# Two stacks of transformer blocks on one core: VectorE and ScalarE wait for the last but one of their own instructions

## The chip, the cores and the metric

The kernel runs on one core of a Trainium2 chip. The metric is the device time of one execution in microseconds, as the median of several runs. Each engine of the core has its own queue of instructions: TensorE (PE) multiplies matrices into PSUM, VectorE (DVE) and ScalarE (ACT) do the elementwise work, GpSimd (POOL) does almost nothing here, and SyncE (SP) issues the loads of weights. Engines are ordered against each other, and here also against themselves, by semaphores.

## The reference, cut to what matters

A sequence of 256 tokens of width 1024 goes through two stacks of two layers each, all in fp32.

```python
# first stack, layer by layer
h = x * (1 + sc_m) + sh_m                      # modulation by a projection of c
u, q, k, v, g_out, a_low = split(h @ w_in)
y = concat(s5(u), gla(q, k, v, g_out, a_low)) @ w_out
x = layer_norm(ALPHA * x + (1 + gt_m) * y)
h = x * (1 + sc_f) + sh_f
f = swiglu(h) if layer == 0 else moe(h)        # 8 experts, the best 2 of a token
x = layer_norm(ALPHA * x + (1 + gt_f) * f)
# second stack, layer by layer
p = split(rms_norm(x) @ w_in2)
x = x + concat(diff_attention(p), stick_breaking(p), latent_attention(p)) @ w_out2
x = x + memory_attention(rms_norm(x), mem)
x = x + square(relu(rms_norm(x) @ w_ff1)) @ w_ff2
```

`s5` is a complex linear recurrence with 32 groups of 64 states, `gla` a gated linear attention with four heads. The change alters nothing of what is computed.

## The kernel before

The tokens lie as two tiles of 128 partitions. Weights come from HBM in loads of 1 MB into a ring of five slots, `RG`; the order of the loads is fixed, and SyncE issues each when its slot is free. Most weights are multiplied at fp32 accuracy by three matmuls in the reduced format fp32r: ScalarE copies a part of a load into `WH` (`his`, the high part), VectorE subtracts it and writes the rest into `WL` (`los`, the low part), and TensorE adds high x high, high x low and low x high. In the mixture of experts one such split handles 2048 columns, elsewhere mostly 1024, and a third pair of buffers lies in `MW`. The same split is made of the activations (`HTR`, `ATR`).

The program has these stages in order: a "start" in which the modulation, the first projection and the setup of the recurrence's matrices are interleaved; for each layer of the first stack the two mixers, the output projection with its layer norm, and the dense feed-forward or the experts; then for each layer of the second stack the three attentions, the memory attention and a feed-forward block. Within "start", the mixers, the outputs and the second stack, an order written out by hand (`ORDERS`, one string for each stage and engine) interleaves strands of work on each engine. TensorE's queue also holds filler matmuls on constants (`idle`, `pe_warm`), a fixed number of them at fixed places.

Each engine is driven by an object of class `Engine`. `did` issues an instruction; on all engines but TensorE it first calls `order`, which lets the new instruction wait until the engine's previous one, `prev`, has ended. For that the previous instruction raises the engine's own semaphore (`own`), if it raises no other already (`told`). `wait` leaves a wait out when an equal or later value of the same semaphore has been waited for before (`known`). A wait for another engine's work is given ahead of the call by `wait_ge`. The helpers `tt`, `ts`, `stt`, `red`, `cp`, `rcp`, `scan` and `act` (lines 170 to 208 of the profile) all go through `did`, so the profile names these helpers' lines: L171 is `tt`, L207 `act`, L128 the wait, L150 a DMA's issue. TensorE has `ordered = False`: its instructions don't wait for each other.

Of the kernel before, what the change touches and what calls it, by code (L numbers as in the profile page):

```python
# [115 lines left out]
class Engine:  # L116
# [297 lines left out]
def build(nc, w):  # L414
    ctx = ExitStack()
    with ctx:
# [225 lines left out]
        def v_mod(v, i):  # L642
# [11 lines left out]
            v.ts(MC[:, a_ + 8:a_ + 16], MC[:, a_ + 8:a_ + 16], 1.0, None, ADD)  # L654
# [22 lines left out]
        def v_sums(v, i):  # L677
            g = i // 4
            v.wait_ge(sums_in, 3)
            for k in (i % 4 * 2, i % 4 * 2 + 1):  # L680
                ld = W.of["sums", i, k][0]
                v.wait_ge(W.landed[ld.slot], ld.use)
                for m, at in enumerate(SUMS_AT[g]):
                    x = v.stt(at, ld.dst[:, m, :], sm(24 + k, 1), at, MUL, ADD)
# [35 lines left out]
        def v_ln_cols(v, l, gain, bias, isc):  # L720
            c = 48 * l + 8 * isc
            s, b = MC[:, c:c + 8], MC[:, c - 8:c]
            v.tt(sm(304, 8), LNC[:, bias:bias + 8], s, MUL)
            v.tt(b, b, sm(304, 8), ADD)
# [22 lines left out]
        def v_h_mod(v, r, l, isc, then=lambda: None):  # L747
            def scaled(q):
                v.wait_ge(hm_pe, r, f"q{q}")
                for k in range(2):  # L750
                    c = 48 * l + 8 * isc + 2 * q + k
                    x = v.ts(H[:, q % 2, k * 256:(k + 1) * 256], PS[:, HM_BANKS[r][q], k * 256:(k + 1) * 256], MC[:, c:c + 1],
# [53 lines left out]
        def v_project(v, key, blocks, PR, ahead, between=lambda j: None, scale=1.0):  # L806
            for j, (c0, nb) in enumerate(blocks):
# [6 lines left out]
                v.ts(PR[:, 1, c0:c0 + nb], PS[:, 5 if j % 2 == 0 else 7, 0:nb], scale, None, MUL).then_inc(proj_v)  # L814
# [8 lines left out]
        def v_root(v, st, src, scale, eps, n):  # L823
            return v.ts(ST[:, st:st + n], src, scale, eps, MUL, ADD)
# [4 lines left out]
        def v_rsqrt(v, dst, st, n):  # L829
            m, t = ST[:, st:st + n], ST[:, st + 64:st + 64 + n]  # L830
            v.rcp(dst, t)
            v.tt(t, dst, m, MUL)
            v.stt(t, t, -0.5, dst, MUL, MUL)
            return v.stt(dst, t, 1.5, dst, ADD, MUL)

        def v_rms_sum(v, x, n, scr, st):

            r = sm(st, 2 * n)
            v.tt(scr, x, x, MUL)
            v.red(r.rearrange("p (t n) -> p t n", t=2), scr, ADD)  # L840
            return r

        def v_rms_scale(v, x, r, n, dd, gain):
            v.tt(x, x, r.rearrange("p (t n) -> p t n", t=2).unsqueeze(3).broadcast_to([128, 2, n, dd]), MUL)
            return v.tt(x, x, gain.unsqueeze(1).broadcast_to([128, 2, n, dd]), MUL)
# [101 lines left out]
        def v_gla(v, l):  # L947
# [12 lines left out]
            v.tt(tA, tA, tB, SUB)  # L960
            v.ts(tA, tA, 1.0 / 16.0, None, MUL)
            one = COL[:, 1:2].broadcast_to([128, 64])
            for c in range(2):
                for ch in range(4):
                    x = v.scan(bT[:, c, ch * 64:(ch + 1) * 64], one, tA[:, c, ch * 64:(ch + 1) * 64])
# [7 lines left out]
            v.tt(T3, B3[:, :, 63:64].broadcast_to([128, 8, 64]), B3, SUB).then_inc(gla_v, "kd")  # L973
            yield
            v.wait_ge(gla_a, l, "ekd")
            v.tt(tA, kT, tA, MUL).then_inc(gla_v, "kdT")
# [17 lines left out]
            for c in range(2):  # L994
# [27 lines left out]
                for i in range(4):  # L1022
                    yield
                    v.wait_ge(gla_pe, l, f"sc{c}{i}")
                    v.tt(SMX[:, 0:512], PS[:, 1, :], KC[:, K_MASK:K_MASK + 512], MUL)
# [7 lines left out]
                    v.red(SR[:, i % 2], SMX.rearrange("p (l i) -> p i l", l=7), ADD).then_inc(gla_v, f"SR{c}{i}")  # L1033
# [8 lines left out]
            for t in range(2):  # L1042
                yield
                v.wait_ge(gla_a, l, f"silu{t}")
                v.tt(H[:, t, 512:1024], H[:, t, 512:1024], GSC[:, t].rearrange("p h n -> p (h n)"), MUL)

        def a_gla(a, l):
# [3 lines left out]
            a.act(tB, tB, ACT.Exp, scale=-1.0)  # L1051
            a.act(tB, tB, ACT.Ln, bias=1.0).then_inc(gla_a, "ln")
# [8 lines left out]
            a.act(tA, tA, ACT.Exp).then_inc(gla_a, "ekd")  # L1061
# [74 lines left out]
        def v_angle(v, o, a, k):  # L1136
            v.ts(k, a, 1.0 / (2.0 * math.pi), MAGIC, MUL, ADD)
            v.ts(k, k, MAGIC, None, SUB)
            v.stt(o, k, -C1, a, MUL, ADD)
            v.stt(o, k, -C2, o, MUL, ADD)  # L1140
            return v.ts(o, o, PI_IN, -PI_IN, MIN, MAX)


        def v_s5_rows(v):
# [11 lines left out]
            v.ts(pr(29), pr(8), 4.0, None, MUL)  # L1156
# [3 lines left out]
            v.tt(pr(15), pr(15), pr(16), ADD)  # L1160
            v.rcp(pr(15), pr(15))
# [3 lines left out]
            v.rcp(pr(5), pr(5))  # L1165
            v.stt(pr(6), pr(4), 1.0, pr(5), ADD, MUL)
            v.stt(pr(7), pr(4), 2.0, pr(5), MUL, MUL)
            v.tt(pr(26), pr(6), pr(6), MUL)
            v.tt(pr(26), pr(26), pr(26), MUL)
# [3 lines left out]
            v.ts(pr(12), pr(12), -2.0, None, MUL)  # L1173
            v.ts(pr(13), pr(12), 1.0, None, ADD)
            v.tt(pr(13), pr(13), pr(7), MUL)
            v.tt(pr(13), pr(13), pr(12), ADD)
# [4 lines left out]
            v.tt(pr(16), pr(16), pr(17), ADD)  # L1181
            v.tt(pr(16), pr(16), pr(15), MUL)
            v.tt(pr(17), pr(14), pr(0), MUL)
            v.tt(pr(18), pr(13), pr(1), MUL)
            v.tt(pr(17), pr(17), pr(18), SUB)
            v.tt(pr(17), pr(17), pr(15), MUL)
            v.ts(pr(19), pr(13), 1.0, None, ADD)

            def times(re, im, a, b):
                v.tt(pr(re), pr(a[0]), pr(b[0]), MUL)  # L1190
                v.tt(pr(18), pr(a[1]), pr(b[1]), MUL)
                v.tt(pr(re), pr(re), pr(18), SUB)
                v.tt(pr(im), pr(a[0]), pr(b[1]), MUL)
                v.tt(pr(18), pr(a[1]), pr(b[0]), MUL)
                return v.tt(pr(im), pr(im), pr(18), ADD)
# [113 lines left out]
        def v_s5_in(v, l):  # L1309
# [7 lines left out]
            for k in range(4):  # L1317
                dst = XBS[l][(k + 1) % 2]
                a_, b_ = (P_CR, P_CI) if k == 0 else AB[0]
                v.tt(dst[:, 0], src[:, 0], col(l, a_, 16), MUL)  # L1320
                v.tt(XT, src[:, 1], col(l, b_, 16), MUL)
                v.tt(dst[:, 0], dst[:, 0], XT, SUB)
                v.tt(dst[:, 1], src[:, 1], col(l, a_, 16), MUL)
                v.tt(XT, src[:, 0], col(l, b_, 16), MUL)
                v.tt(dst[:, 1], dst[:, 1], XT, ADD)
# [14 lines left out]
        def v_s5_out(v, l):  # L1340

            ct = [CT[:, z].rearrange("p (i h) -> p i h", i=16) for z in range(2)]
            for s in range(4):
                a_, b_ = AB[s]
                v.tt(CTT[0], ct[0], col(l, a_, 32), MUL)
                v.tt(CTT[1], ct[1], col(l, b_, 32), MUL)
                v.tt(CWS[l][:, 0, :, s, :], CTT[0], CTT[1], ADD)
                if l == 0:
                    yield
                v.tt(CTT[0], ct[1], col(l, a_, 32), MUL)  # L1350
                v.tt(CTT[1], ct[0], col(l, b_, 32), MUL)
                v.tt(CWS[l][:, 1, :, s, :], CTT[0], CTT[1], SUB)
# [13 lines left out]
            v.ms(RT[:, :, :, 0:1], 0.0).then_inc(sw_v, "decay")  # L1366
# [53 lines left out]
        def v_s5(v, l):  # L1420
# [17 lines left out]
            v.tt(G3, G3, G4, SUB)  # L1438
# [5 lines left out]
            v.tt(G1, G1, G3, SUB).then_inc(s5_v, "Hr")  # L1444
            v.tt(G3, COF, G4, MUL)
            v.tt(G2, SIF, G2, MUL)
            v.tt(G3, G3, G2, ADD).then_inc(s5_v, "Hi")
# [4 lines left out]
            for i in range(2):  # L1452
# [5 lines left out]
                v.tt(w1, w1, y, MUL).then_inc(s5_v, f"g{i}")  # L1458
# [6 lines left out]
        def a_s5(a, l):  # L1465
# [9 lines left out]
            a.act(COF, COF, ACT.Sin, bias=COL[:, 0:1], scale=-1.0)  # L1475
# [178 lines left out]
        def v_ln_sum(v, gt, t, h):  # L1654
            c = slice(h * 512, (h + 1) * 512)
            v.tt(H[:, t, c], PS[:, 2 * t + h, :], gt[:, c], MUL)
            v.stt(X[:, t, c], X[:, t, c], ALPHA, H[:, t, c], MUL, ADD)
            v.bn(BNS[:, t, 6 * h:6 * h + 6], X[:, t, c])

        def v_ln_var(v, t):  # L1660
            v.ag(BNM[:, t], BNS[:, t])
            v_root(v, t, BNM[:, t, 1:2], 1.0, 1e-5, 1).then_inc(ln_v, f"var{t}")

        def v_ln_scale(v, r, t, src):
            v.wait_ge(ln_a, r, f"root{t}")
            v_rsqrt(v, SS_LN[:, t:t + 1], t, 1)
            v.ts(X[:, t], src[:, t], BNM[:, t, 0:1], SS_LN[:, t:t + 1], SUB, MUL).then_inc(ln_v, f"n{t}")
# [15 lines left out]
        def v_ln_rest(v, r, to):  # L1683

            v.wait_ge(ln_in, 2 * r + 2)
            for t in range(2):
                v.tt(to[:, t], X[:, t], GAIN, MUL)
                yield
                x = v.tt(to[:, t], to[:, t], BIAS_LN, ADD)
# [240 lines left out]
        def v_second_in(v):  # L1930
# [3 lines left out]
            v.stt(G_DA, G_DA, 0.125, sm(658, 2), MUL, MUL)  # L1934
# [29 lines left out]
        def v_router(v):  # L1964
            one8 = COL[:, 1:2].broadcast_to([128, 8])
            lg, mx, gt_, eq, cs, ex = (AR[:, 8528 + i * 8:8536 + i * 8] for i in range(6))
            for t in range(2):
                v.wait_ge(rt_pe, 0, f"logits{t}")
                v.tt(lg, PS[:, t, 0:8], RB, ADD)
                v.top8(mx, lg)  # L1970
                v.ts(gt_, lg, mx[:, 1:2], None, ALU.is_gt)
                v.ts(eq, lg, mx[:, 1:2], None, ALU.is_equal)
                v.scan(cs, one8, eq)
                v.red(sm(280, 1), gt_, ADD)
                v.ts(cs, cs, sm(280, 1), 2.0, ADD, ALU.is_le)
                v.tt(eq, eq, cs, MUL)
                v.tt(gt_, gt_, eq, ADD)
# [3 lines left out]
                v.ts(sm(281, 1), sm(281, 1), 1.0, None, ADD)  # L1981
                v.rcp(sm(281, 1), sm(281, 1))
# [3 lines left out]
                v.tt(gt_, gt_, ex, MUL)  # L1986
                v.ts(CW[:, :, t], gt_, sm(281, 1), None, MUL)
            v.wait_ge(rt_pe, 0, "ranks")
            for t in range(2):
                v.ts(RK[:, :, t], PS[:, 2, t * 8:t * 8 + 8], 1.0, None, ADD)  # L1990
                v.tt(RK[:, :, t], RK[:, :, t], SEL[:, t, :], MUL)
# [1662 lines left out]
```

## Time and profile before

| | |
|---|---|
| median of 3 runs | 2759.44 us (2758.56 to 2762.29) |
| time of the profiled execution, its span | 2762.29 us, 2762.3 us |
| TensorE busy | 2515.9 us, 91% |
| VectorE busy | 2080.6 us, 75%, 2252 instructions |
| ScalarE busy | 1462.3 us, 53%, 1534 instructions |
| DMA | 598 MB, mean 217 GB/s |

The span runs from the first to the last instruction of the profiled execution; it is the slowest of the three runs. Busy time of TensorE includes modelled ends of matmuls. The chain of waits is followed back from the last instruction: at each step to what released it, or to the instruction in front of it on its engine; "issue" in it is time in which an engine waited for nothing that the profile shows, and a name with q, as DVEq, is an instruction that the engine's queue handles by itself, such as a wait.

### The profile page before, as it was taken

What the parts mean: (1) busy time and instruction counts of PE and PEld (TensorE: products, weight loads), DVE (VectorE), ACT (ScalarE), POOL (GpSimd) and SP (SyncE); (2) the same over time, 40 slices, a digit from 0 to 9 for tenths busy, and PEclk for the clock granted to TensorE, in tenths of its full rate; (3) what the DMA queues carried; (4) which work ended last, traced back from release to release, by engine and by line L of the source; (5) the groups of instructions that cost most, each with busy time, mean ns of one, the idle gap of its engine ahead of it and who ended that gap; (6) DMA issues with size and microseconds to landing.
All of it is one profiled execution on the core that took longest, in us unless ns stands there. A gap on an engine that the chain in (4) does not pass through costs nothing.

```text
span 2762.3 us, 32433 instructions
## 1 busy us (share of the span) xinstructions
PE 2515.9 (91%) x12361; PEld 2014.9 (73%) x12361; DVE 2080.6 (75%) x2252; ACT 1462.3 (53%) x1534; POOL 18.0 (1%) x29
## 2 busy tenths in 40 slices
PE   7998799977876999999999999999888999978998
PEld 3646577766455888888888888876777887868787
DVE  7886886676775898989898998996766554875554
ACT  2413333433143777777777777764545444544543
POOL 0000000000100000000000000000000000000000
PEclk9997899999887999999999999999999999988999
DMA  8461257743142999999999999995213553503452
GB/s 285 142 191 40 98 206 275 251 157 122 63 153 74 370 354 361 349 355 362 356 361 375 361 361 359 354 345 170 89 47 107 179 187 102 183 1 107 138 183 92
DMA packets 274342, 598.12 MB, mean 217 GB/s; under 512 B 28721, under 2 KB 37247, under 8 KB 273025
## 3 DMA queue, kind: packets, MB, share of 16 engines
q1 hardware_dynamic: 252144, 580.30, 59.1%
q10 hardware_dynamic: 22034, 15.67, 2.0%
q8 instruction: 99, 1.62, 0.2%
q14 instruction: 65, 0.53, 0.1%
HBM read 594.87 MB, written 1.06 MB: 216 GB/s over the span
## 4 chain that ended last, share of the span: by engine, by line
PE 68%; DVE 24%; ACT 4%; issue 2%; DMA 1%; ACTq 1%; DVEq 0%; POOLq 0%
PE PS L215 65%; DVE WL L171 5%; PE PS L237 3%; DVE AR L171 2%; ACT WH L207 2%; DVE MOD L171 2%; DVE WF L171 1%; DVE MW L171 1%; DVE HF L171 1%; DVE H L171 1%; DVE SMALL L182 1%; DVE HTR L171 1%; DVE X L171 1%; DVE H L176 1%; ACT AR L207 1%
## 5 line engine op out<-in xcount | busy, mean ns | idle before, releaser
L171 DVE TENSOR_TENSOR WL<-RG,WH 128x1024 fp32r<-128x1024 f32 (+1 forms) x558 | 919.4, 1648 | 359.6 <-ACT WH L207 325.8
L207 ACT ACTIVATE WH<-RG 128x1024 fp32r<-128x1024 f32 (+1 forms) x558 | 781.8, 1401 | 615.8 <-PE PS L215 562.5
L215 PE MATMUL PS<-WH,HTR 128*128 128x512 f32 (+2 forms) x2856 | 834.3, 390 | 40.5 <-DVE HTR L171 14.2
L215 PEld LDWEIGHTS PS<-WH,HTR 128*128 128x128 f32 x2856 | 538.7, 190 | 153.7 <-DVE HTR L171 15.6
L215 PE MATMUL PS<-WL,HTR 128*128 128x512 f32 (+2 forms) x1428 | 497.1, 387 | 1.0 <-DVE WL L171 0.9
L215 PE MATMUL PS<-WH,ATR 128*128 128x512 f32 x1624 | 455.5, 392 | 17.8 <-DVE WL L171 9.8
L215 PEld LDWEIGHTS PS<-WH,ATR 128*128 128x128 f32 x1624 | 304.7, 189 | 82.3 <-DVE WL L171 16.3
L215 PE MATMUL PS<-MW,HTR 128*128 128x512 f32 x1332 | 330.1, 395 | 1.2 <-DVE MW L171 0.7
L215 PEld LDWEIGHTS PS<-WL,HTR 128*128 128x128 f32 x1428 | 271.5, 190 | 54.8 <-DVE WL L171 2.0
L215 PEld LDWEIGHTS PS<-MW,HTR 128*128 128x128 f32 x1332 | 244.5, 188 | 55.6 <-DVE MW L171 6.8
L171 DVE TENSOR_TENSOR MW<-RG,MW 128x2048 fp32r<-128x2048 f32 x112 | 256.8, 2293 | 12.0 <-DVE ATR L171 0.5
L215 PE MATMUL PS<-WL,ATR 128*128 128x512 f32 x812 | 263.8, 391 | 0.0
L207 ACT ACTIVATE MW<-RG 128x2048 fp32r<-128x2048 f32 x112 | 215.1, 1920 | 69.9 <-PE PS L215 67.4
L215 PEld LDWEIGHTS PS<-WL,ATR 128*128 128x128 f32 x812 | 153.2, 189 | 31.8
L237 PE MATMUL PS<-KC,AR 128*128 128x128 f32 (+2 forms) x744 | 112.4, 283 | 35.0 <-DVE AR L171 11.4
L237 PEld LDWEIGHTS PS<-KC,AR 128*128 128x128 f32 (+2 forms) x744 | 91.6, 147 | 58.2 <-DVE AR L171 13.8
L207 ACT ACTIVATE AR<-PS,SMALL 128x128 f32<-128x128 f32 (+2 forms) x146 | 77.5, 531 | 61.4 <-PE PS L215 43.7
L207 ACT ACTIVATE AR<-PS 128x512 f32<-128x512 f32 (+2 forms) x110 | 63.3, 575 | 84.1 <-PE PS L215 37.6
L215 PE MATMUL PS<-RG,CZ 128*4 128x512 f32 x192 | 91.1, 628 | 9.9 <-DMA RG<-in_mod_w 9.9
L215 PE MATMUL PS<-KC 128*128 128x128 f32 x686 | 88.5, 285 | 0.0
L215 PEld LDWEIGHTS PS<-KC 128*128 128x128 f32 x686 | 85.8, 201 | 1.5 <-issue 0.7
L171 DVE TENSOR_TENSOR ATR<-PS,ATR 128x512 fp32r<-128x512 f32 x102 | 70.6, 692 | 12.0 <-ACT ATR L207 1.8
(230 smaller groups left out, 2013.6 us busy)
## 6 DMA issues: line engine op xcount, KB each, us to landing
RG<-in_moe_w_gate SPq DMA_DIRECT2D x112, 1024.0 KB, 5.7
RG<-in_moe_w_up SPq DMA_DIRECT2D x112, 1024.0 KB, 6.0
RG<-in_moe_w_down SPq DMA_DIRECT2D x112, 1024.0 KB, 6.2
RG<-in_w_ff SPq DMA_DIRECT2D x64, 1024.0 KB, 5.1
RG<-in_mod_w SPq DMA_DIRECT2D x48, 1024.0 KB, 5.2
RG<-in_w_in SPq DMA_DIRECT2D x34, 1024.0 KB, 5.9
RG<-in_w_out SPq DMA_DIRECT2D x16, 1024.0 KB, 5.1
RG<-in_ffn_w_gate SPq DMA_DIRECT2D x14, 1024.0 KB, 5.2
```

What stands on the lines that cost most here:

```text
L171: return self.did(lambda: self.e.tensor_tensor(o, a, b, op))
L176: return self.did(lambda: self.e.tensor_scalar(o, a, s1, s2, op0, op1))
L182: return self.did(lambda: self.e.tensor_reduce(out=o, in_=a, op=op, axis=AX.X))
L207: return self.did(lambda: self.e.activation(o, a, f, bias=bias, scale=scale))
L215: return self.did(lambda: self.e.matmul(o, l, r, start=start, stop=stop))
L237: return self.did(lambda: self.e.transpose(o, a, perm))
```

## The change

`order` now waits for the last but one instruction, `before`, unless the attribute `last` was read ahead of the call: `v.last.tt(...)` waits for the last one, as every call did. The previous instruction still raises a semaphore in each case. The issue of a DMA always waits for the last one.

```diff
     def __init__(self, e, own, end):
         self.e, self.own, self.end, self.ends = e, own, end, 0
-        self.prev, self.known = None, {}
+        self.prev, self.before, self.strict, self.known = None, None, False, {}
...
+    @property
+    def last(self):
+
+        self.strict = True
+        return self
+
     def order(self):
-        if self.prev is not None:
-            if self.prev.told is None:
-                self.prev.then_inc(self.own)
-            self.wait(*self.prev.told)
+
+        if self.prev is not None and self.prev.told is None:
+            self.prev.then_inc(self.own)
+        need = self.prev if self.strict else self.before
+        self.strict = False
+        if need is not None:
+            self.wait(*need.told)
 
     def did(self, make):
         if self.ordered:
             self.order()
-        self.prev = Ins(make() if self.e is not None else None, self)
+        self.prev, self.before = Ins(make() if self.e is not None else None, self), self.prev
         return self.prev
 
     def dma(self, dst, src):
         if self.ordered:
-            self.order()
+            self.last.order()
```

Some 115 lines of the program are marked, where an instruction reads or overwrites what the one in front of it works on. Of VectorE's 2252 instructions 688 come from marked lines, of ScalarE's 24. Two examples:

```diff
         def v_rsqrt(v, dst, st, n):
             m, t = ST[:, st:st + n], ST[:, st + 64:st + 64 + n]
-            v.rcp(dst, t)
-            v.tt(t, dst, m, MUL)
-            v.stt(t, t, -0.5, dst, MUL, MUL)
-            return v.stt(dst, t, 1.5, dst, ADD, MUL)
+            v.last.rcp(dst, t)
+            v.last.tt(t, dst, m, MUL)
+            v.last.stt(t, t, -0.5, dst, MUL, MUL)
+            return v.last.stt(dst, t, 1.5, dst, ADD, MUL)
...
             v.tt(g4[0], CO, VZ[:, :, :, 0, :], MUL)
             v.tt(g4[1], SI, VZ[:, :, :, 1, :], MUL)
-            v.tt(G1, G1, G2, ADD)
+            v.last.tt(G1, G1, G2, ADD)
```

The splits of the weights (`his`, `los`) and most evictions of PSUM are not marked. The rest of the diff is more marks of this kind, and `overflow` keeps `before` beside `prev`.

## Rows read from the trace of the kernel before

**Rows 1.** The page: span, busy time, chain by engine

```profile
span 2762.3 us, 32433 instructions
PE 2515.9 (91%) x12361; PEld 2014.9 (73%) x12361; DVE 2080.6 (75%) x2252; ACT 1462.3 (53%) x1534; POOL 18.0 (1%) x29
...
PE 68%; DVE 24%; ACT 4%; issue 2%; DMA 1%; ACTq 1%; DVEq 0%; POOLq 0%
```

**Rows 2.** Busy time (count) in three stretches; then clock, DMA share, GB/s

```profile
0.00:870.00 870.00, 711.55 (x3626) 523.70 (x3627) 633.25 (x912) 276.65 (x343) 18.04 (x29) 0.89 0.47 159
870.00:1865.00 995.00, 984.60 (x4540) 812.69 (x4539) 898.57 (x526) 759.79 (x547) 0.00 (x0) 1.00 0.96 353
1865.00:2762.30 897.30, 819.78 (x4199) 678.50 (x4197) 548.77 (x814) 425.82 (x644) 0.00 (x0) 0.96 0.37 122
```

**Rows 3.** Chain of waits among the experts: start us, us, what

```profile
1225.38 16.36 PE PS L215 x72
1241.73 0.44 PE PS L237 x4
```

**Rows 4.** Chain of waits in the start, VectorE behind itself

```profile
85.93 0.70 DVE MOD L171
86.64 0.02 issue
86.66 0.70 DVE MOD L171
...
88.88 0.03 issue
88.91 0.02 DVEq L128
88.93 0.04 issue
88.98 1.24 DVE WL L171
```

**Rows 5.** Chain of waits, first and last unmarked VectorE piece counted

```profile
16.46 0.29 DVE AR L171
...
2757.17 0.69 DVE X L171
```

**Rows 6.** Chain of waits, first and last unmarked ScalarE piece counted

```profile
134.57 0.62 ACT H L207
...
2565.27 0.48 ACT HTR L207
```

**Rows 7.** ScalarE in order of time: start us, us, line, operation

```profile
1989.61 0.37 ACT L208 ACTIVATE HF<-PS,SMALL 128x128 f32<-128x128 f32 x1
1989.87 0.19 ACT L208 ACTIVATION_READ_ACCUMULATOR HF<-PS,SMALL 128x1 f32 x1
1990.10 0.37 ACT L208 ACTIVATE HF<-PS,SMALL 128x128 f32<-128x128 f32 x1
```

**Rows 8.** Groups by shape: busy us, mean ns; idle before, releasers

```profile
L171 DVE TENSOR_TENSOR WL<-RG,WH 128x2048 fp32r<-128x2048 f32 x224 | 513.5, 2292 | 56.0 <-ACT WH L207 37.3 <-DVE HTR L171 0.5
L171 DVE TENSOR_TENSOR ATR<-PS,ATR 128x512 fp32r<-128x512 f32 x102 | 70.6, 692 | 12.0 <-ACT ATR L207 1.8
L207 ACT ACTIVATE WH<-RG 128x2048 fp32r<-128x2048 f32 x224 | 430.2, 1921 | 145.1 <-PE PS L215 130.7 <-issue 1.5 <-DMA RG<-in_moe_w_up 0.8
L207 ACT ACTIVATE WH<-RG 128x1024 fp32r<-128x1024 f32 x324 | 343.7, 1061 | 458.9 <-PE PS L215 420.4 <-POOLq L159 16.4 <-DMA RG<-in_ffn_w_down 13.9
```

**Rows 9.** Busy time in short stretches; the sum is of six

```profile
sum 120.00, PE 119.85 PEld 78.06 DVE 99.89 ACT 49.43 POOL 4.34; mean PE 19.98 PEld 13.01 DVE 16.65 ACT 8.24 POOL 0.72
...
680.00:700.00 20.00, 0.66 (x2) 0.28 (x2) 19.38 (x15) 0.84 (x2) 0.00 (x0) 0.50 0.20 56
1123.00:1247.00 124.00, 123.92 (x576) 102.58 (x575) 113.63 (x68) 95.62 (x70) 0.00 (x0) 1.00 0.97 356
```

**Rows 10.** The page: filler matmuls on constants

```profile
L215 PE MATMUL PS<-KC 128*128 128x128 f32 x686 | 88.5, 285 | 0.0
```

More of the change, by code:

```diff
@@ L751, in scaled @@
                     c = 48 * l + 8 * isc + 2 * q + k
-                    x = v.ts(H[:, q % 2, k * 256:(k + 1) * 256], PS[:, HM_BANKS[r][q], k * 256:(k + 1) * 256], MC[:, c:c + 1],
+                    x = (v.last if k == 0 and q >= 2 else v).ts(H[:, q % 2, k * 256:(k + 1) * 256], PS[:, HM_BANKS[r][q], k * 256:(k + 1) * 256], MC[:, c:c + 1],
                              MC[:, c - 8:c - 7], MUL, ADD)
@@ L813, in v_project @@
                 v.wait_ge(W.used, parts[-1].i + 1)
-                v.ts(PR[:, 1, c0:c0 + nb], PS[:, 5 if j % 2 == 0 else 7, 0:nb], scale, None, MUL).then_inc(proj_v)
+                v.last.ts(PR[:, 1, c0:c0 + nb], PS[:, 5 if j % 2 == 0 else 7, 0:nb], scale, None, MUL).then_inc(proj_v)
                 between(j)
@@ L823, in v_root @@
         def v_root(v, st, src, scale, eps, n):
-            return v.ts(ST[:, st:st + n], src, scale, eps, MUL, ADD)
+            return v.last.ts(ST[:, st:st + n], src, scale, eps, MUL, ADD)
         def a_root(a, st, n):
@@ L964, in v_gla @@
                 for ch in range(4):
-                    x = v.scan(bT[:, c, ch * 64:(ch + 1) * 64], one, tA[:, c, ch * 64:(ch + 1) * 64])
+                    x = v.last.scan(bT[:, c, ch * 64:(ch + 1) * 64], one, tA[:, c, ch * 64:(ch + 1) * 64])
             x.then_inc(gla_v, "bT")
@@ L1050, in a_gla @@
             a.act(tB, tA, ACT.Abs)
-            a.act(tB, tB, ACT.Exp, scale=-1.0)
-            a.act(tB, tB, ACT.Ln, bias=1.0).then_inc(gla_a, "ln")
+            a.last.act(tB, tB, ACT.Exp, scale=-1.0)
+            a.last.act(tB, tB, ACT.Ln, bias=1.0).then_inc(gla_a, "ln")
             yield
@@ L1136, in v_angle @@
         def v_angle(v, o, a, k):
[L1137 to L1141, printed above, removed]
+            v.last.ts(k, a, 1.0 / (2.0 * math.pi), MAGIC, MUL, ADD)
+            v.last.ts(k, k, MAGIC, None, SUB)
+            v.last.stt(o, k, -C1, a, MUL, ADD)
+            v.last.stt(o, k, -C2, o, MUL, ADD)
+            return v.last.ts(o, o, PI_IN, -PI_IN, MIN, MAX)
         def v_s5_rows(v):
@@ L1155, in v_s5_rows @@
             yield
-            v.ts(pr(29), pr(8), 4.0, None, MUL)
+            v.last.ts(pr(29), pr(8), 4.0, None, MUL)
             v_angle(v, pr(27), pr(29), pr(9))
@@ L1159, in v_s5_rows @@
             v.tt(pr(16), pr(1), pr(1), MUL)
-            v.tt(pr(15), pr(15), pr(16), ADD)
-            v.rcp(pr(15), pr(15))
+            v.last.tt(pr(15), pr(15), pr(16), ADD)
+            v.last.rcp(pr(15), pr(15))
             yield
@@ L1172, in v_s5_rows @@
             v.tt(pr(12), pr(11), pr(11), MUL)
[L1173 to L1176, printed above, removed]
+            v.last.ts(pr(12), pr(12), -2.0, None, MUL)
+            v.last.ts(pr(13), pr(12), 1.0, None, ADD)
+            v.last.tt(pr(13), pr(13), pr(7), MUL)
+            v.last.tt(pr(13), pr(13), pr(12), ADD)
             v.tt(pr(14), pr(6), pr(10), MUL)
@@ L1365, in v_s5_out @@
             v.cp(RT, byjq(P_R))
-            v.ms(RT[:, :, :, 0:1], 0.0).then_inc(sw_v, "decay")
+            v.last.ms(RT[:, :, :, 0:1], 0.0).then_inc(sw_v, "decay")
         def pe_s5(pe, l):
@@ L1457, in v_s5 @@
                 v.ts(w1, w1, 0.044715, 1.0, MUL, ADD)
-                v.tt(w1, w1, y, MUL).then_inc(s5_v, f"g{i}")
+                v.last.tt(w1, w1, y, MUL).then_inc(s5_v, f"g{i}")
             for i in range(2):
@@ L1474, in a_s5 @@
             a.act(COF, SIF, ACT.Abs)
-            a.act(COF, COF, ACT.Sin, bias=COL[:, 0:1], scale=-1.0)
+            a.last.act(COF, COF, ACT.Sin, bias=COL[:, 0:1], scale=-1.0)
             a.act(SIF, SIF, ACT.Sin).then_inc(s5_a, "phases")
@@ L1688, in v_ln_rest @@
                 yield
-                x = v.tt(to[:, t], to[:, t], BIAS_LN, ADD)
+                x = v.last.tt(to[:, t], to[:, t], BIAS_LN, ADD)
                 if t:
@@ L1933, in v_second_in @@
             v.cp(sm(592, 74), PS[:, 4, 0:74])
-            v.stt(G_DA, G_DA, 0.125, sm(658, 2), MUL, MUL)
+            v.last.stt(G_DA, G_DA, 0.125, sm(658, 2), MUL, MUL)
             yield
@@ L2349, in inside @@
                     eng.wait_ge(end, count)
-                kept = eng.own, eng.prev, eng.known, eng.end, eng.ends
-                eng.own, eng.prev, eng.known, eng.end, eng.ends = oown.get(key), None, dict(eng.known), OENDS.get(key), 0
+                kept = eng.own, eng.prev, eng.before, eng.known, eng.end, eng.ends
+                eng.own, eng.prev, eng.before, eng.known, eng.end, eng.ends = oown.get(key), None, None, dict(eng.known), OENDS.get(key), 0
                 program()
@@ L2356, in inside @@
                     eng.wait_ge(end, 1)
-                eng.own, eng.prev, eng.known, eng.end, eng.ends = kept
+                eng.own, eng.prev, eng.before, eng.known, eng.end, eng.ends = kept
             if eng.e is None:
@@ L2734, in v_diff @@
             v.tt(lsc, lp[:, :, 0, :], lp[:, :, 1, :], MUL)
-            v.red(LAM, lsc, ADD).then_inc(da_v, "lam")
+            v.last.red(LAM, lsc, ADD).then_inc(da_v, "lam")
             yield
@@ L2770, in v_diff @@
                 v.rcp(s2, s2)
-                v.stt(s2, s2, LAM[:, 0:1], s1, MUL, MUL)
+                v.last.stt(s2, s2, LAM[:, 0:1], s1, MUL, MUL)
                 for h in range(4):
@@ L3039, in a_stick @@
                 x.then_inc(sb_a, f"z{t}")
-                a.act(lg, Z[:, :, 0:wdt], ACT.Abs)
-                a.act(lg, lg, ACT.Exp, scale=-1.0)
-                a.act(lg, lg, ACT.Ln, bias=1.0).then_inc(sb_a, f"l{t}")
+                a.last.act(lg, Z[:, :, 0:wdt], ACT.Abs)
+                a.last.act(lg, lg, ACT.Exp, scale=-1.0)
+                a.last.act(lg, lg, ACT.Ln, bias=1.0).then_inc(sb_a, f"l{t}")
                 yield
@@ L3158, in v_latent @@
             v.tt(s4[3], x1, si, MUL)
-            v.tt(x1, s4[0], s4[1], SUB)
+            v.last.tt(x1, s4[0], s4[1], SUB)
             v.tt(x2, s4[2], s4[3], ADD).then_inc(la_v, "qk")
```

164 lines of the change are left out of this document (82 added, 82 removed).

## The prediction, made before the changed kernel ran

> **What bounds the kernel now.** I read the page first [rows 1]. TensorE is busy in 91% of 2762.3 us, and the chain of waits that ended last lies on it for 68%; VectorE has 24% of the chain and ScalarE 4%. The change touches only VectorE and ScalarE, so the question is where those 24% and 4% lie and how much of them is an instruction standing behind its own predecessor.
>
> The table by stretches [rows 2] splits the span in three. The middle, 870 to 1865 us, holds the mixture of experts: TensorE is busy for 984.6 of 995 us at a granted clock of 1.00. VectorE is busy for 898.6 us there, but the chain of a steady piece is TensorE alone: 72 matmuls in 16.36 us, four transposes in 0.44 us, and again [rows 3]. Before it TensorE is idle for 870 - 711.6 = 158 us, behind it for 897.3 - 819.8 = 78 us. What faster engines beside it can give back lies in these 236 us and in the 10 us of the middle.
>
> The chain in order of time shows what a hand-over from VectorE to itself costs now [rows 4]. Where an instruction waits only for its predecessor, 0.02 to 0.03 us of "issue" stand between them (the multiplications into MOD). Where it also waits for another engine, the wait for its own predecessor is an instruction of the queue, which comes after that predecessor's end: 0.03 + 0.02 + 0.04 = about 0.09 to 0.10 us (the rows marked DVEq L128).
>
> **The change, step by step.** `order` made every instruction wait for `self.prev`. Now it waits for `self.before`, the one ahead of that, unless the call is written `v.last` or `a.last`; DMA issues stay strict. No arithmetic, transfer or order on an engine changes, and no wait is added: the semaphores are raised by the same instructions. An unmarked instruction after a marked one even finds its wait already made. Three prices are to be settled: the gap, an overlap, and how many places of the chain have either.
>
> *The gap.* I followed the chain back and set its pieces beside the calls of the program. On VectorE 410 pieces outside the middle stretch follow another VectorE piece directly and come from a call that the diff does not mark; the first and last stand in [rows 5]. The gaps before them sum to 31.1 us, 0.076 us each. On ScalarE there are 52, with 2.8 us between them, not counting two places (8.6 and 0.4 us) where a table load or a DMA issue stands in between; first and last are in [rows 6]. Marked pieces keep their gaps.
>
> *The overlap.* An instruction that does not wait for its predecessor's end may begin while that one still writes. VectorE has no such pair in this trace, since every one waits. ScalarE has: an activation with an accumulator is followed by a read of the accumulator with no wait between. In [rows 7] the activation begins at 1989.61 and lasts 0.37, so ends at 1989.98, and the read begins at 1989.87, 0.11 us earlier; the next, waiting, activation begins 0.04 us behind the read's end. All 80 such reads of the trace begin 0.09 to 0.10 us ahead of the end (rounded figures make it 0.11 here). I take 0.10 us for ScalarE. For VectorE I scale. Its fixed part is what is left of an instruction when the elements are taken off: 2292 ns at 2048 elements and 692 at 512 give 1.042 ns an element and 0.159 us fixed; ScalarE's 1921 at 2048 and 1061 at 1024 give 0.840 ns and 0.201 us [rows 8]. ScalarE overlaps 0.10 of 0.201, half. Half of 0.159 is 0.080 us, an estimate; the bounds are nothing and the whole 0.159 us. I take the middle because the only unwaited row of this chip gives half.
>
> *The sum ahead of losses.* VectorE: 410 x (0.076 + 0.080) = 64.0 us. ScalarE: 2.8 + 52 x 0.10 = 8.0 us. Bounds: without any overlap on VectorE 31.1 + 8.0 = 39 us, with the whole fixed part 410 x 0.235 + 8.0 = 104 us.
>
> *What takes it back.* Where the chain runs over VectorE while TensorE is also full, the next thing to end late is TensorE. In six stretches of 20 us outside the middle (from 80, 160, 180, 1900, 1940 and 2000 us) TensorE is busy for 119.9 of 120 us though the chain there is mostly VectorE's (the sum row of [rows 9]); 79 of the 410 pieces lie in them. I count these at nothing: 331 x 0.156 = 51.6, with ScalarE 59.6 us. Elsewhere I count three quarters, 45 us. The quarter is a choice: TensorE's filler matmuls on constants (686, 88.5 us busy [rows 10]) are of fixed number and stood in waits that now shrink, and after each shortened stretch another engine's wait or a landing becomes the last to end. A half would make it 30, the whole 60.
>
> *The middle stretch.* VectorE gains most time here by count (526 instructions), but it is covered by TensorE. One expert takes 124 us, in which TensorE is busy for 123.92 [rows 9]; the cover is complete but for the 10.4 us in which TensorE is idle over the whole stretch [rows 2]. I take 4 us of them, bounds 0 and 10. If TensorE were not the cover, the DMA engines would be next: they are busy for 0.96 of the stretch, so 0.04 x 995 = 40 us is the most that could be gained there.
>
> Sum: 45 + 4 = 49 us off the profiled execution's 2762.3 us (span and time agree to a tenth here) gives 2713.3. That execution lies 2.9 us above the median of 2759.4, so on the scale of the median: 2710.5, said as 2711 us. 287 of the 410 pieces lie before 870 us, seven tenths: about 31 us come off before the experts, 4 in them, 14 behind.
>
> **The rivals.**
>
> *Only the gap goes.* VectorE starts nothing before its predecessor has written all, and only the semaphore's way is saved. For it: no row shows a VectorE overlap. Against it: ScalarE's row shows one on a sister engine. Price: 331 x 0.076 = 25.1, with ScalarE's 8.0 it is 33, three quarters 25, with 1 in the middle 26: 2733 us.
>
> *VectorE gains nothing.* If VectorE cannot take up an instruction until the last has drained, waited for or not, and the gap is that time, then a removed wait leaves the start where it was. Against it: the gap has two sizes, 0.02 to 0.03 and 0.09 to 0.10, by the kind of wait [rows 4], so at least the larger is the wait's own. For it: the small gap, 0.02 us, may be nothing but the engine's turn-round. Only ScalarE's 8.0 us would remain, three quarters of it 6, half of it 4: 2753 to 2755 us, on the edge of what can be told from no change. The Trainium skill has this as a rule in "VectorE: DVE Perf Modes", section "The DRAIN you can't avoid": chaining operations without semaphores does not skip the pipeline's flush, and eight copies took as long with a semaphore after each as with one at the end. By that rule the sum for VectorE would be zero; no run here shows it so far, and the two sizes of gap speak against it.
>
> *Everything counts.* The whole 0.159 us overlaps, and no other engine is near: 104 + 10 = 114 us gained, 2645 us. Against it are the stretches in which TensorE is full [rows 9].
>
> *Slower, through TensorE's clock.* The granted clock falls where TensorE has been idle: it is 0.50 from 680 to 700 us, the lower of its two levels (1.2 of 2.4 GHz), where TensorE worked for 0.66 of 20 us [rows 9]. Between the stages the work arrives in bursts, and the filler matmuls were set beside waits of the old length. If shorter VectorE steps put the idle pieces so that the clock falls at the start of a stretch that TensorE bounds, each microsecond at the lower level loses half. To eat 49 us takes 98 us at the lower level, to be slower by 5.5 us 109 us. One such fall at the start of the experts' stretch that lasted 120 us would give 2759 - 49 + 60 = 2770 us. Against it: less waiting makes TensorE's idle time smaller, not larger, and its long stretches stand at 1.00 now.
>
> **How the numbers follow.** A measurement of this kernel tells a difference from none at about 0.2%, 5.5 us. Chances: the forecast 0.67, with a range of its own from 2680 (all pieces count at the middle price, 72 + 8 in the middle) to 2730 (a half of 59.6, nothing in the middle). Only the gap 0.13, at 2733. VectorE gains nothing 0.08, of which 0.03 falls beyond 0.2% and 0.05 within. Everything counts 0.06. Slower 0.06. So faster 0.67 + 0.13 + 0.03 + 0.06 = 0.89, same 0.05, slower 0.06. Range for 8 in 10: 2670 to 2746 us. Its upper end takes in the rival that saves only the gap with half its gain lost (2759 - 13 = 2746); its lower end is the forecast with VectorE's overlap two fifths larger (0.11 us, 410 x 0.187 + 8 = 85, with 4 in the middle 89: 2670). Left out are the empty gain (0.08), the slower case (0.06) and the farther part of "everything counts" (some 0.04).
>
> **What would show it.** In the changed profile, unmarked VectorE instructions in a row should begin some 0.08 us before the end of the one in front (the splits into WL at 1 us and 2 us, the products into MOD), and unmarked activations some 0.10 us; marked ones should keep 0.02 to 0.10 us behind it. If VectorE's instructions touch without overlapping, it is the gap alone; if they keep the gaps of [rows 4], it is the second rival. The stretch of the experts should stay within 985 to 995 us, VectorE's chain share should fall from 24% to about 22%, and the first 870 us should shrink by some 31 us. The prediction is wrong if the overlap is there and the stretches do not shrink (TensorE or a transfer took over), or if the mean clock falls below 0.951 by a few hundredths.

## The result, and the profile after

The changed kernel takes **2680.66 us** (median of 5 runs, 2679.93 to 2684.01) against 2759.44 us (2758.56 to 2764.82) for the kernel before: a ratio of 0.9716, 95% interval 0.9699 to 0.9734, so 78.8 us less. The forecast was 2711 us, 49 less; the range 2670 to 2746 holds the result.

The page of the changed kernel (its span, the busy time of each engine, and below the dots the chain's shares) answers to [rows 1]:

```profile
span 2678.1 us, 32291 instructions
PE 2479.7 (93%) x12361; PEld 1998.7 (75%) x12361; DVE 1986.8 (74%) x2252; ACT 1394.3 (52%) x1534; POOL 20.2 (1%) x29
...
PE 82%; DVE 10%; issue 3%; ACT 2%; DMA 2%; ACTq 0%; DVEq 0%; POOLq 0%
```

TensorE, VectorE, ScalarE and GpSimd have as many counted instructions as before. The chain has moved: VectorE held 24% of it and holds 10%, TensorE went from 68% to 82%. The three stretches of [rows 2], cut at the same TensorE instructions (columns as there):

```profile
0.00:823.00 823.00, 694.84 (x3620) 516.45 (x3621) 595.65 (x912) 263.52 (x343) 20.21 (x29) 0.91 0.50 168
823.00:1807.00 984.00, 977.97 (x4547) 813.51 (x4546) 870.19 (x526) 733.85 (x548) 0.00 (x0) 1.00 0.97 356
1807.00:2678.10 871.10, 806.91 (x4199) 668.78 (x4197) 520.97 (x814) 396.98 (x644) 0.00 (x0) 0.97 0.37 126
```

The cuts are given to a microsecond; by the starts themselves (823.8 and 1807.0 us) the first stretch is 46 us shorter, the second 12 and the third 26. Together these are the 84 us between the two profiled executions, 2762.3 - 2678.1. The granted clock rose from 0.89 to 0.91 in the first and from 0.96 to 0.97 in the third, over the whole span from 0.951 to 0.964.

**The overlap is there.** VectorE in order of time in the changed kernel (start, duration, line, operation). The code of these lines is the setup of the recurrence: product, product, difference (marked), product, product, sum (marked).

```profile
188.54 0.42 DVE L180 TENSOR_TENSOR AR<-AR,PC 128x256 f32<-128x256 f32 x1
188.89 0.42 DVE L180 TENSOR_TENSOR BLK<-AR,PC 128x256 f32<-128x256 f32 x1
189.34 0.43 DVE L180 TENSOR_TENSOR AR<-AR,BLK 128x256 f32<-128x256 f32 x1
189.68 0.42 DVE L180 TENSOR_TENSOR AR<-AR,PC 128x256 f32<-128x256 f32 x1
190.01 0.42 DVE L180 TENSOR_TENSOR BLK<-AR,PC 128x256 f32<-128x256 f32 x1
```

The first ends at 188.96 and the second, unmarked, starts at 188.89, 0.07 us earlier. The difference, marked, starts at 189.34, 0.03 us behind the second's end (189.31). The next two, unmarked, start 0.09 us ahead of the end in front (189.77 and 190.10). I set all VectorE instructions of the two traces side by side in their order. Of the unmarked pairs that adjoin in both, leaving out 24 that the last section treats, 973 of 1012 overlap; the median start is 0.082 us *before* the predecessor's end. Before the change 917 unmarked pairs with a second wait stood 0.104 us behind it, 307 with one wait 0.035 us. Marked pairs kept their gaps, 0.034 and 0.105 us. ScalarE shows the same (start, duration, line, operation):

```profile
1922.42 0.45 ACT L216 ACTIVATE WF<-PS 128x128 f32<-128x128 f32 x2
1922.79 0.59 ACT L216 ACTIVATE HF<-PS 96x512 f32<-96x512 f32 x1
1923.29 0.43 ACT L216 ACTIVATE WF<-PS 128x128 f32<-128x128 f32 x2
```

The second starts 0.08 us before the first's end, the third 0.09 us before the second's. Over 647 adjoining activations the median is 0.099 us before the end; it was 0.092 us behind it.

**Where the time came off**, by the start of the same TensorE instruction in both traces (my own count; times of before, us):

| stretch of before | before | after | gain | clock before, after |
|---|---|---|---|---|
| 0 to 207 | 197.1 | 184.4 | 12.8 | 0.95, 0.98 |
| 207 to 240 | 33.0 | 25.0 | 8.0 | 0.74, 1.00 |
| 240 to 700 | 460.0 | 445.9 | 14.1 | 0.90, 0.91 |
| 700 to 870 | 170.1 | 158.8 | 11.3 | 0.82, 0.83 |
| 870 to 1865 (experts) | 995.0 | 983.2 | 11.8 | 1.00, 1.00 |
| 1865 to 2522 | 657.2 | 638.2 | 19.1 | 0.96, 0.97 |
| 2522 to 2566 | 43.8 | 36.1 | 7.7 | 0.82, 1.00 |
| 2566 to 2755 | 188.5 | 189.6 | -1.1 | 1.00, 0.99 |

Two short stretches stand out: 16 us come off in 77 us, and the clock went from 0.74 and 0.82 to 1.00. No step of the forecast had them.

### The profile page after: what moved, and what is told of

Same layout as the page of the kernel before. It is cut to its first block, busy times and chain, and to the rows that moved or that the text cites. A ratio compares the mean times of both kernels' runs of the same rounds, so it can differ in the third digit from the quotient of the medians.

```text
span 2678.1 us, 32291 instructions
## 1 busy us (share of the span) xinstructions
PE 2479.7 (93%) x12361; PEld 1998.7 (75%) x12361; DVE 1986.8 (74%) x2252; ACT 1394.3 (52%) x1534; POOL 20.2 (1%) x29
## 4 chain that ended last, share of the span: by engine, by line
PE 82%; DVE 10%; issue 3%; ACT 2%; DMA 2%; ACTq 0%; DVEq 0%; POOLq 0%
PE PS L224 79%; PE PS L246 4%; DMA MOD<-in_s_b_im 1%; DVE H L180 1%; DVE AR L180 1%; DVE WF L180 1%; DVE MOD L180 1%; ACT WH L216 1%; DVE SMALL L191 1%; DVE HF L180 1%; ACT AR L216 1%; DVE WL L180 0%; DVE WF L209 0%; DVE X L180 0%; DVE H L188 0%
## 5 line engine op out<-in xcount | busy, mean ns | idle before, releaser
L180 DVE TENSOR_TENSOR MW<-RG,MW 128x2048 fp32r<-128x2048 f32 x112 | 256.0, 2286 | 11.8 <-ACT MW L216 11.8
L216 ACT ACTIVATE AR<-PS,SMALL 128x128 f32<-128x128 f32 (+2 forms) x146 | 68.8, 523 | 51.1 <-PE PS L224 46.1
```

The lines of the kernel that those rows point to most:

```text
L180: return self.did(lambda: self.e.tensor_tensor(o, a, b, op))
L216: return self.did(lambda: self.e.activation(o, a, f, bias=bias, scale=scale))
```

## The experiments

Where a kernel makes instructions strict again, it does so by one more flag:

```diff
-        need = self.prev if self.strict else self.before
+        need = self.prev if self.strict or self.always else self.before
```

**One engine at a time.** In e1 `a_program` sets `a.always = True` at its start, in e2 `v_program` sets `v.always = True`.

> The changed kernel, but ScalarE waits for its last instruction everywhere, as before; only VectorE is let go. If the gain is the sum of hand-overs on the chain, ScalarE's 52 places at 0.154 us (8 us, three quarters 6) come back: 2686 to 2689 us, against 2681 for the whole change. If ScalarE was never the last to end, 2681. If ScalarE carries more than its places on the chain, 2695 and above.

> The changed kernel, but VectorE waits for its last instruction everywhere; only ScalarE is let go. If the hand-overs on the chain add up, 6 to 8 us are gained: 2751 to 2754 us against 2759. If the two engines need each other (one alone only moves the wait to the other), 2757 to 2760. Together with the run of VectorE alone the two gains should sum to 78 us; a sum well under that means that they share it.

VectorE alone: 2698.78 us, ratio 0.9782 (0.9765 to 0.9800), 62 us less than before. ScalarE alone: 2748.87 us, 0.9952 (0.9939 to 0.9966), 12 us less, where its expectation had 6 to 8. Together 74 of 78. Without ScalarE's part 18 us are missing, more than its places on the chain had made me expect: the time of e1 lies above the bound that its expectation drew at 2695. VectorE carries about four fifths of the gain, and the rival by which it gains nothing is gone.

**The clock at 207 us.** The chain of before, in order of time, ahead of that stretch:

```profile
205.71 0.70 DVE MOD L171
206.41 0.02 issue
206.43 0.57 DVE MOD L171
207.00 0.04 issue
207.04 5.04 PE PS L215 x25
```

TensorE's own rows (start, duration, operation, idle time and who ended it), first before, then after:

```profile
207.04 0.71 PE L215 MATMUL PS<-WF 64*128 64x128 f32 x4 [1.02 <-DVE MOD L171]
```

```profile
192.34 1.80 PE L224 MATMUL PS<-AR,HF 128*63 128x128 f32 x15
194.07 0.60 PE L224 MATMUL PS<-WF 64*128 64x128 f32 x3
```

Before, TensorE waits 1.02 us for MOD, and in the stretch behind it the clock is at its lower level for part of the time. After, VectorE has MOD done in time and TensorE doesn't stop. The stretch that follows, in four kernels: busy times (counts) of PE, PEld, DVE, ACT, POOL, then clock, DMA share, GB/s. Before:

```profile
207.00:240.00 33.00, 32.95 (x144) 25.38 (x145) 22.33 (x33) 3.70 (x8) 4.53 (x6) 0.74 0.19 64
```

ScalarE alone relaxed (e2):

```profile
206.00:239.00 33.00, 32.48 (x140) 25.64 (x141) 22.14 (x33) 3.36 (x8) 4.55 (x6) 0.74 0.19 64
```

VectorE alone relaxed (e1):

```profile
195.55:220.55 25.00, 25.00 (x145) 19.27 (x145) 19.64 (x33) 3.69 (x8) 4.98 (x6) 1.00 0.24 85
```

The whole change:

```profile
194.00:219.00 25.00, 25.00 (x146) 19.20 (x145) 19.79 (x33) 3.47 (x8) 4.97 (x6) 1.00 0.24 85
```

TensorE is full or nearly so in all four; with some 145 matmuls the stretch takes 33 us at a clock of 0.74 and 25 at 1.00. It was 33 to 34 us in each of the three profiled kernels with a strict VectorE (before, e2, e4), and 25.0 us in each of the eight with a relaxed one. So it is VectorE's hand-overs that decide over this fall: a wait of one microsecond went, and eight came off behind it. That the wait itself brings the fall is argued from the order of the rows; no run took this one wait away and nothing else.

**Does waiting alone set the clock?** e4 is the kernel before with more of TensorE's filler matmuls in the memory attention, where before has waits of 0.66 to 1.01 us ahead of 2541.

```diff
-            pe.idle(PS[:, 3, 0:128], KC, 10)
+            pe.idle(PS[:, 3, 0:128], KC, 13)
...
-            pe.idle(PS[:, 3, 0:128], KC, 8)
+            pe.idle(PS[:, 3, 0:128], KC, 10)
...
-                    if (t, b) == (0, 0):
-                        pe.idle(PS[:, 6, 0:128], KC, 6)
+                    if t == 0:
+                        pe.idle(PS[:, 6, 0:128], KC, (9, 2)[b])
```

> The kernel before, with all its waits, and only more filler matmuls of TensorE in the memory attention of both layers of the second stack (10 became 13, 8 became 10, 6 became 9, and 2 more ahead of the second pair of heads), so that TensorE idles less there. Theory that a part of the gain is TensorE's clock: the 13.7 us at the lower level that the trace of before has from 2541 us on vanish, as they vanished with the change, and the same matmuls take 2.0 instead of 3.5 us; about 6 us are gained in that stretch, 2753 us. Theory that the whole gain is hand-overs of VectorE and ScalarE: nothing is gained, and fillers that outlast their waits cost up to 4.8 us: 2759 to 2764.

2759.65 us, ratio 0.9999 (0.9982 to 1.0015): as a whole no gain that can be told, where the theory of the clock had 6 us. At the place itself the fall went. The same matmuls and the waits ahead of them in TensorE's rows, before:

```profile
2539.64 0.66 PE L237 MATMUL PS<-KC,AR 128*128 128x128 f32 x4 [1.01 <-ACT AR L208]
2541.01 0.96 PE L237 MATMUL PS<-KC,AR 128*128 128x128 f32 x4 [0.72 <-ACT AR L208]
2541.76 3.52 PE L215 MATMUL PS<-MOD,AR 128*128 128x64 f32 x16
```

In e4:

```profile
2547.05 0.65 PE L237 MATMUL PS<-KC,AR 128*128 128x128 f32 x4 [0.34 <-ACT AR L208]
...
2548.43 0.66 PE L237 MATMUL PS<-KC,AR 128*128 128x128 f32 x4 [0.28 <-ACT AR L208]
2548.92 2.05 PE L215 MATMUL PS<-MOD,AR 128*128 128x64 f32 x16
```

After the change:

```profile
2460.75 0.66 PE L246 MATMUL PS<-KC,AR 128*128 128x128 f32 x4 [0.47 <-ACT AR L217]
2461.84 0.65 PE L246 MATMUL PS<-KC,AR 128*128 128x128 f32 x4 [0.44 <-ACT AR L217]
2462.34 2.05 PE L224 MATMUL PS<-MOD,AR 128*128 128x64 f32 x16
```

The sixteen products take 3.52 us behind waits of 1.01 and 0.72, and 2.05 us behind the shorter ones of e4 and of the change. The stretch from 2522 came down from 43.8 to 38.4 us in e4. But in the same execution the stretch from 1865 to 2058, which e4 doesn't touch, took 197.9 us at a clock of 0.89 instead of 193.0 at 0.92. Some falls of the clock come and go between executions, so a single one is not to be booked as a gain.

For the whole I therefore take many runs. Over 23 runs of the kernel before on one chip the mean granted clock went from 0.947 to 0.957, and 0.01 more of it went with 19 us less time (correlation -0.94). The whole change has a mean clock of 0.963 over its runs against 0.953 on that chip: about 19 us by that slope, an estimate, as 0.963 lies outside the range of the fit. That leaves 59 of the 78 us for the hand-overs. The same reckoning splits e1 (clock 0.959) into 11 and 49 and e2 (0.954) into 3 and 10.

How far this slope carries is uncertain. Nine further runs of before on the same chip, those beside e5, give 10 us for 0.01 (correlation -0.77), and in e8 below the mean clock is 0.002 higher still with no time gained. From the other side, the clock records of the two profiled executions have TensorE busy for 168 us at the lower level before and for 111 us after (my own count); half of the difference, 28 us, is about the most that this can have saved. So the clock's part is estimated at 10 to 28 us, 19 in between, and the hand-overs' part at 50 to 68, 59 in between. No run changed the clock alone, so this division is argued and not shown.

**The experts.** In e3 both engines are strict from the start of `v_moe` and `a_moe` to their ends. In e6 only the splits are strict, in the whole kernel (`his` and `los` set `always` at their start and clear it at their end). e9 is e3 with the splits relaxed again.

> The changed kernel, but both engines wait for their last instruction within the experts' stretch. By the forecast (TensorE covers that stretch, 4 us gained there) 2685 us. By the traces (the stretch went from 995.0 to 983.2 us, 11.8 us) 2692 us, with the stretch back at 995 us. If the stretch merely starts earlier and the transfers set its length, 2681.

> The changed kernel, but every split of weights (his on ScalarE, los on VectorE) waits for its engine's last instruction, as before. The splits are 50 of the 410 counted VectorE pieces outside the experts' stretch, with 5.2 us of gaps and 0.08 us of overlap each: 9 us, three quarters 7; within the experts nearly all the gain (10 to 12 us) is theirs. Theory of hand-overs: 17 to 21 us slower than the whole change, 2698 to 2702. If the splits lie under TensorE everywhere but in the experts' stretch: 2691 to 2693. If they carry most of the gain, above 2715.

> The whole change, but among the experts every instruction of VectorE and ScalarE outside the splits of the weights waits for its predecessor again; only the splits overlap there. With everything strict the experts' stretch was 994.7 us, with only the splits strict 984.8, with nothing strict 983.2. Theory A (each boundary between two experts needs only about a microsecond, and either part of the work gives it): the stretch stays within 983 to 987 us and the whole time within 2680 to 2685 us. Theory B (the other work beside the splits, the choice of tokens and the copies of the activations, holds the whole gain, the splits none): the stretch is back at 993 to 995 us and the time at 2690 to 2693 us. Between the two, at 988 to 991 us, the gain is shared.

e3 took 2692.41 us, 0.9753 (0.9734 to 0.9771); e6 2688.80, 0.9750 (0.9736 to 0.9765); e9 2684.45, 0.9726 (0.9705 to 0.9746). The experts' stretch in each (columns as above; the whole change has 984.0 with VectorE busy for 870.19). e3:

```profile
826.00:1821.00 995.00, 984.65 (x4541) 813.10 (x4541) 898.45 (x526) 759.59 (x547) 0.00 (x0) 1.00 0.96 353
```

e6:

```profile
826.00:1811.00 985.00, 978.30 (x4539) 812.29 (x4539) 881.71 (x526) 735.72 (x546) 0.00 (x0) 1.00 0.97 356
```

e9:

```profile
822.00:1808.00 986.00, 979.17 (x4539) 814.24 (x4538) 881.90 (x526) 754.01 (x547) 0.00 (x0) 1.00 0.97 355
```

All strict, the stretch is back at 995. With only the splits strict it keeps ten of its twelve microseconds, and with only the splits relaxed it keeps nine. So neither part carries the gain: either suffices for most of it. I had expected e6 to lose 17 to 21 us in all and it lost 6 to 8, four of them in the dense feed-forward, where the splits are most of VectorE's work. e9 came out as its first theory said.

Not all of the twelve microseconds are hand-overs. The first matmuls of the stretch, before, after the change and in e9 (start, duration, operation, idle time and who ended it):

```profile
875.27 3.53 PE L215 MATMUL PS<-WH,HTR 128*128 128x512 f32 x8 [3.81 <-DVE HTR L171]
```

```profile
827.97 2.08 PE L224 MATMUL PS<-WH,HTR 128*128 128x512 f32 x8 [3.27 <-DVE HTR L180]
```

```profile
827.04 3.06 PE L225 MATMUL PS<-WH,HTR 128*128 128x512 f32 x8 [3.81 <-DVE HTR L181]
```

By its clock records the kernel before is at the lower level from 875.5 to 878.9 us and again from 1862.0 us on, and the changed kernel is at the higher level throughout the stretch. That is about 1.5 us at its start and 0.8 at its end, so 2.3 of the 11.8 us come through the clock. e1, e3 and e9 have the fall at the start too, e6 has none. From 880 to 1865 us in times of before, behind that start, the same matmuls come 9.2 us sooner with everything relaxed, 8.8 with only the splits relaxed (e9), 8.7 with VectorE alone (e1), 7.6 with only the splits strict (e6) and 0.1 with both engines strict (e3). With everything relaxed 0.6 to 1.2 us of this come off once an expert in the first five, nothing in the next two, and some 5 us behind 1810 us. I read it so that at a boundary TensorE is late by less than a microsecond through VectorE's line, and that any shortening of that line ahead of it buys this once; which instruction it waits for there was not tried.

A split pair shows its own price. VectorE's rows in e6 and in the whole change, two splits each:

```profile
852.14 4.69 DVE L181 TENSOR_TENSOR WL<-RG,WH 128x2048 fp32r<-128x2048 f32 x2
```

```profile
849.24 4.48 DVE L180 TENSOR_TENSOR WL<-RG,WH 128x2048 fp32r<-128x2048 f32 x2
```

4.69 - 4.48 = 0.21 us for the one hand-over between two unmarked instructions, the second of which has another wait as well; by the medians 0.104 + 0.082 = 0.19.

**Would still looser waits give more?** e7 lets the splits wait for the last but two; e5 is the changed kernel itself, run beside it.

```diff
-        need = self.prev if self.strict else self.before
+        need = self.prev if self.strict else self.third if self.far else self.before
```

> The changed kernel again, beside the three others of this call: 0.9716 of the kernel before, about 78 us, with the granted clock some 0.01 above that of before.

> The changed kernel, but a split of weights waits only for the last but two of its engine's instructions. If waiting for the last but one already takes the wait off (it has ended, and its semaphore has arrived, before the last one's stream is read), nothing more is to be had: within 0.2% of the whole change. If the arrival of the last but one's semaphore still holds an instruction back, the gaps between splits shrink further and 2 to 8 us are gained.

e5 2682.38 us, 0.9719 (0.9706 to 0.9732); e7 2680.66, 0.9715 (0.9702 to 0.9728): the same. At the splits one instruction of slack is all that can be used; elsewhere looser waits were not tried.

**More fillers around the router**, where the clock of the changed kernel is low (e8: 24, 28, 9 and 14 fillers more at four waits):

> The changed kernel, and filler matmuls of TensorE in its four idle spells around the router (24 ahead of the last layer norm's transposes, 28 ahead of the router's logits, 9 ahead of the ranks, 14 ahead of the first gathering). In the changed kernel's trace the clock is at its lower level from 785 to 823 us, and there the 48 small matmuls of the logits take 10.4 us, the ranks 2.3 and the first gathering 5.9. Theory of the clock: at the higher level these take about half, 7 to 9 us are gained, 2672 to 2674 us. If those matmuls are not the last to end, or the fillers outlast their waits, 2679 to 2685.

2681.87 us, 0.9717 (0.9704 to 0.9730): no difference from the whole change; the 7 to 9 us of the theory of the clock did not come. The stretch before the experts, first in the changed kernel, then in e8:

```profile
665.00:824.00 159.00, 128.36 (x625) 90.92 (x626) 106.86 (x209) 42.36 (x66) 9.90 (x12) 0.83 0.30 100
```

```profile
667.00:823.00 156.00, 141.72 (x772) 104.60 (x773) 106.87 (x209) 41.86 (x65) 9.91 (x12) 0.90 0.30 102
```

The clock there rose from 0.83 to 0.90 and the stretch lost 2.7 us. The same execution gave it back elsewhere: 2.8 us from 240 to 329 and 1.5 us from 1865 to 2058, in times of before. No kernel of these beats the changed one.

## Why the prediction was right, and where it missed

**The direction and the price of a hand-over: right.** The forecast put 0.080 us of overlap on VectorE, half its fixed part, because the only unwaited row of the trace [rows 7] showed half on ScalarE. The median is 0.082 us. ScalarE's 0.10 us is 0.099. Unmarked instructions overlap and marked ones keep 0.03 to 0.10 us, as the forecast said they would. That VectorE would overlap the same share of its fixed part as ScalarE was carried over from one engine to the other without a reason, so the agreement to 2 ns is in part luck.

**The rivals.** "Only the gap goes" (2733 us) falls with the overlap. "VectorE gains nothing" falls with e1, which gains 62 us with VectorE alone. Its rule from the Trainium skill, "VectorE: DVE Perf Modes", section "The DRAIN you can't avoid", that chaining operations without semaphores does not skip the pipeline's flush, is not what this kernel shows: an unwaited instruction starts 0.082 us before its predecessor's end. The same section of the Trainium skill adds that a next operation that is not held starts earlier; the trace agrees with that, in 973 of 1012 pairs. "Everything counts" (2645 us) was too much.

**Counting nothing where TensorE is full: right.** The six stretches of [rows 9] gained about 0.6 us in 120, by the starts of the same instructions, where 79 pieces at 0.156 us would have made 12.

**Outside the experts, at equal clock: right in size as far as the clock's part can be told.** Of the estimated 59 us of hand-overs some 9 lie among the experts, which leaves 50; the forecast had 45. With the clock's part at either end of its 10 to 28 us it would be 59 or 41. The choice of three quarters was therefore near, though it could not be checked piece by piece, because the chain itself moved: VectorE's share was to fall from 24% to 22% and fell to 10%, so this sign was missed. I read it so that where VectorE had been last by a few tenths of a microsecond TensorE now is, and the whole stretch changes hands in the chain.

**"I take 4 us of them, bounds 0 and 10": the middle was mis-sized.** It gave 11.8 us, and at 983.2 us the stretch left the 985 to 995 us that the forecast had named. 2.3 us of it are the two falls of the clock; the hand-overs gave some 9.5, more than twice the 4 and just inside the upper bound. That bound was TensorE's idle time in the stretch, 10.4 us. But idle time shrank only from 10.4 to 6.0 us; busy time shrank by 6.6, with the same matmuls, and the clock accounts for only 2.3 of that. One group of them there, before and after (count, busy us, mean ns, idle time before them and its releasers):

```profile
L215 PE MATMUL PS<-MW,HTR 128*128 128x512 f32 x1332 | 330.1, 395 | 1.2 <-DVE MW L171 0.7
```

```profile
L224 PE MATMUL PS<-MW,HTR 128*128 128x512 f32 x1332 | 326.3, 394 | 0.0
```

3.8 us of this group's busy time went, though the work is the same and none of it lies in the two falls. Its matmuls are recorded as 395 ns long while one starts every 0.227 us (72 in 16.36 us [rows 3]), so a short wait between two of them can hide under the modelled end of the first. TensorE's busy time held waiting in this way, and its idle time was no upper bound for what faster neighbours could give.

**"Three quarters of ScalarE's 8.0": somewhat low.** e2 gains 12 us and e1 lacks 18; at equal clock, by the same estimate, both make it about 10, of which one to three lie among the experts, the fall at their start included.

**The clock: the missing term.** The sum had none; the only word on the clock was the rival "Slower, through TensorE's clock", with the sign the other way. Its own "against", that less waiting makes TensorE's idle time smaller, named what happened, but no price was put on it. [rows 2] had the material: 0.89 in the first stretch. Estimated at 19 us (10 to 28), it is likely the largest part of the 30 us by which the time fell below the forecast; the experts are 7 to 8 us, their own falls included. By stretches the forecast of 31, 4 and 14 us came out as 46, 12 and 26, and the two short stretches with the risen clock are 8 us of the first and 8 us of the last. The result lies at the very end of the forecast's own range (2680 to 2730), an end that was to be reached by all 410 pieces counting in full. It was reached by terms that the sum did not have, so that the number fell inside is partly luck.

## What to carry to other kernels

An engine that waits for its own last instruction pays the semaphore's way and the overlap, here 0.12 to 0.19 us a pair; letting it wait for the last but one, and marking the true dependences, recovers both, and at the splits still looser waits added nothing. When neighbours of TensorE get faster, put a price on the clock too: here a spell at the lower level that cost 8 us went together with a wait of one microsecond, and 0.01 of mean clock went with 19 us of 2760 over 23 runs and with 10 over nine others. Don't use TensorE's idle time as an upper bound, and don't book a single clock fall seen in one execution.

## What the runs showed of the hardware beyond that

Not every unmarked pair overlapped. In the changed kernel's linear attention VectorE writes the states of two heads in turn, to partitions from 0 and from 64. Its rows there (start, duration):

```profile
670.81 1.25 DVE L194 COPY WF<-PS 64x128 f32<-64x128 f32 x4 [0.46 <-PE PS L224]
...
675.17 0.69 DVE L184 TENSOR_SCALAR MOD<-PS 128x512 f32<-128x512 f32 x1
675.89 0.72 DVE L188 SCALAR_TENSOR_TENSOR WF<-WF,SMALL,PS 64x128 f32<-64x128 f32 x2
676.65 2.13 DVE L180 TENSOR_TENSOR WF<-WF 128x128 f32<-128x128 f32 x6
```

MOD ends at 675.86 and the next starts at 675.89; that pair ends at 676.61 or 676.62 and the next starts at 676.65. None of them is marked, and yet each keeps 0.03 us behind the one in front. The Trainium skill, "VectorE: DVE Perf Modes", section "Two Vector instructions with no wait between them", has a rule for it: an instruction whose input or output starts in another group of 32 partitions than what the engine last read or wrote in that memory is held until every earlier one has finished. The trace agrees. By the partitions in the code the rule names 24 adjoining unmarked pairs, and all 24 start 0.031 to 0.033 us behind the end; of the 1012 pairs that the rule doesn't name, 973 overlap. Most of the other 39 have a wait for another engine that ends later, or follow a reciprocal or a reduction (0.014 to 0.018 us behind its end); I did not try these apart.

It stays open why the clock fell at some places in one execution and not in the next: the fall from 210 us was in all three profiles with a strict VectorE and in none of the others, while a spell from 1990 us was longer in e4, which leaves that place alone, and the stretch from 2522 us was at 1.00 in e2 too, where the waits of 1.01 and 0.72 us had shrunk to 0.87 and 0.43.
